# A hybrid encoder block on 8 cores: attention probabilities of every second step multiplied on VectorE instead of GpSimd

### Which function is being tuned?

```python
# B=2, S=4096, D=2048; 8 query heads and 2 key heads of 128; blocks of 128 queries, window 128
h = rms_norm(x, attn_norm_w)
q, k, v, gate_b, gate_c, u = split(h @ w_in)
# banded attention: every block of 128 queries against 3 blocks of keys
scores = einsum(q_block, k_band) * scale + alibi_bias          # outside the window: -1e30
probs  = softmax(concat([scores, sink], -1))[..., :-1]          # the sink only adds to the sum
attn   = einsum(probs.astype(v.dtype), v_band)
conv   = gate_b * dwconv3(gate_c * u, mix_conv_w, mix_conv_b)
x = x + concat([rms_norm(attn), rms_norm(conv)]) @ w_out
h = rms_norm(x, ffn_norm_w)
x = x + (silu(dwconv3(h @ w_gate)) * (h @ w_up)) @ w_down
out = rms_norm(x, final_norm_w)
```

### What does the change do?

In odd steps the multiplication by the reciprocal is issued by VectorE right behind the reciprocal, with a wait for it; it signals a new semaphore, `pnd`. In even steps GpSimd does it as before and signals `pn`. The waits of the transposition, the exponential and the reciprocal count on the one or the other.

```diff
@@ Sems
         self.pn = s("pn")
+        self.pnd = s("pnd")
@@ pool_program
     def probabilities(n):
         hq, i, nq, nk = att(n)
+        if n % 2 == 1:
+            return
         e.wait_ge(s.rcp, n + 1)
@@ pe_program
     def turn(n):
         hq, i, nq, nk = att(n)
-        e.wait_ge(s.pn, n + 1)
+        if n % 2 == 0:
+            e.wait_ge(s.pn, n // 2 + 1)
+        else:
+            e.wait_ge(s.pnd, n // 2 + 1)
@@ act_program
     def exp_scores(n):
         e.wait_ge(s.smin, n + 1)
-        if n >= 2:
-            e.wait_ge(s.pn, n - 1)
+        if n >= 2 and n % 2 == 0:
+            e.wait_ge(s.pn, n // 2)
+        elif n >= 2:
+            e.wait_ge(s.pnd, n // 2)
@@ dve_program
     def reciprocal(n):
         hq, i, nq, nk = att(n)
         e.wait_ge(s.s_exp, n + 1)
-        if n >= 3:
-            e.wait_ge(s.pn, n - 2)
-        e.reciprocal(out=st[0:nq, ST_RCP + n % 3:ST_RCP + n % 3 + 1], in_=st[0:nq, ST_DEN + n % 3:ST_DEN + n % 3 + 1]).then_inc(s.rcp, 1)
+        rcp = st[0:nq, ST_RCP + n % 3:ST_RCP + n % 3 + 1]
+        if n >= 3 and n % 2 == 1:
+            e.wait_ge(s.pn, (n - 3) // 2 + 1)
+        elif n >= 3:
+            e.wait_ge(s.pnd, (n - 3) // 2 + 1)
+        e.reciprocal(out=rcp, in_=st[0:nq, ST_DEN + n % 3:ST_DEN + n % 3 + 1]).then_inc(s.rcp, 1)
+        if n % 2 == 1:
+            if n >= 3:
+                e.wait_ge(s.t_mm, n - 2)
+            e.wait_ge(s.rcp, n + 1)
+            e.tensor_scalar_mul(out=m.pn[n % 3][0:nq, 0:nk], in0=m.pf[n % 2][0:nq, 0:nk], scalar1=rcp).then_inc(s.pnd, 1)
```

### What did one profiled run look like?

The page is one execution under the profiler, slowest core; times in us unless marked ns, Lnnn a source line. Parts: engine busy times, 40 slices in busy tenths (PEclk is TensorE's granted clock), DMA queues, the critical chain, the costliest instruction groups (busy, mean ns, idle before and its releaser), DMA issues.

```text
span 1395.9 us, 21823 instructions; the slowest of 8 cores (1394.3 to 1395.9 us)
## 1 busy us (share of the span) xinstructions
PE 1353.0 (97%) x8373; PEld 794.4 (57%) x8442; DVE 644.4 (46%) x984; ACT 354.4 (25%) x666; POOL 207.5 (15%) x262
## 2 busy tenths in 40 slices
PE   5999998999999999999999999999999999999997
PEld 3667666666666555554455554445555445555467
DVE  4566667645533444443234444224444323444446
ACT  4645655632233311110011111001111000111233
POOL 1125545510010000000000000000000000100142
PEclk9999999999999999999999999999999999999999
DMA  9793332334973744443445443427444333961005
GB/s 222 197 156 63 60 62 47 62 62 99 249 130 52 124 81 76 75 76 57 83 62 102 76 76 61 76 49 117 76 76 76 56 70 65 164 106 31 0 36 207
DMA packets 34645, 126.21 MB, mean 90 GB/s; under 512 B 3944, under 2 KB 4208, under 8 KB 32496
## 3 DMA queue, kind: packets, MB, share of 16 engines
q0 software_dynamic: 23504, 97.37, 42.3%
q1 hardware_dynamic: 11040, 27.45, 5.9%
HBM read 213.78 MB, written 8.39 MB: 159 GB/s over the span
## 4 chain that ended last, share of the span: by engine, by line
PE 88%; DVE 4%; issue 3%; DMA 2%; ACT 2%; SPq 0%; DVEq 0%; ACTq 0%
PE ps L672 22%; PE ps L692 21%; PE ps L712 16%; PE ps L553 12%; PE ps L608 8%; PE ps L751 5%; DMA arena<-xB 1%; DMA arena<-xA 1%; DVE arena L1027 1%; PE ps L529 1%; PE ps L518 1%; PE ps L596 1%; PE ps L581 1%; PE ps L602 0%; DVE arena L1068 0%
## 5 line engine op out<-in xcount | busy, mean ns | idle before, releaser
L672 PE MATMUL ps<-arena 128*128 128x342 bf16 x2112 | 317.2, 308 | 0.0
L692 PE MATMUL ps<-arena 128*128 128x512 bf16 x1364 | 303.8, 379 | 2.5 <-issue 0.2
L672 PEld LDWEIGHTS ps<-arena 128*128 128x128 bf16 x2112 | 205.9, 97 | 110.3
L553 PE MATMUL ps<-arena 128*128 128x342 bf16 (+1 forms) x1536 | 235.7, 308 | 0.1
L692 PEld LDWEIGHTS ps<-arena 128*128 128x128 bf16 x1408 | 137.3, 98 | 163.0 <-issue 0.5
L712 PE MATMUL ps<-arena 128*128 128x512 bf16 x1035 | 227.3, 379 | 1.1
L921 ACT ACTIVATE arena<-arena 128x1024 f32<-128x1024 f32 x44 | 54.6, 1242 | 605.6 <-DVE arena L1148 605.6
L553 PEld LDWEIGHTS ps<-arena 128*128 128x128 bf16 x1536 | 146.1, 97 | 69.0 <-issue 0.4
L712 PEld LDWEIGHTS ps<-arena 128*128 128x128 bf16 x1056 | 103.3, 98 | 124.6
L1171 DVE TENSOR_TENSOR arena<-ps,arena 128x512 f32<-128x512 f32 x96 | 66.5, 693 | 156.4 <-PE ps L712 151.3
L608 PE MATMUL ps<-arena 128*128 128x342 bf16 x768 | 113.9, 308 | 1.5 <-DVE arena L1130 1.0
(11 more groups left out here) (109 smaller groups left out, 1005.5 us busy)
## 6 DMA issues: line engine op xcount, KB each, us to landing
arena<-w_gate POOLq DMA_DIRECT2D x44, 512.0 KB, 6.3
arena<-w_up POOLq DMA_DIRECT2D x44, 512.0 KB, 6.3
arena<-w_down POOLq DMA_DIRECT2D x16, 1408.0 KB, 12.6
arena<-w_in POOLq DMA_DIRECT2D x32, 512.0 KB, 6.3
arena<-xT SPq DMA_DIRECT2D x16, 513.0 KB, 17.8
arena<-w_out POOLq DMA_DIRECT2D x16, 512.0 KB, 6.5
arena<-xB SPq DMA_DIRECT2D x16, 321.0 KB, 17.4
arena<-xA SPq DMA_DIRECT2D x16, 320.0 KB, 15.9
```

The source lines that it names most:

```text
L553: ins = e.matmul(ps[:, bk * 512:bk * 512 + n], lhsT=m.wob[:, (b + 4) % 8, kc, :], rhs=m.h1T[:, kc, c0:c0 + n], start=(kc == 0), stop=(kc = ...
L672: ins = e.matmul(ps[:, (GATE_BANK + k) * 512:(GATE_BANK + k) * 512 + SEG], lhsT=m.gub[:, sl, kc, :], rhs=m.h2T[:, kc, SEG * k:SEG * (k + 1 ...
L692: ins = e.matmul(ps[:, off:off + w], lhsT=m.gub[:, sl, kc, :], rhs=m.h2T[:, kc, cc:cc + w], start=(kc == 0), stop=(kc == 15))
```

### How fast was the old version?

| | |
|---|---|
| time, median of 3 runs | 1398.33 us (1398.2 to 1398.8) |
| profiled execution: its own time | 1396.92 us |
| profiled execution: span of the slowest core | 1395.9 us |
| spans of all 8 cores | 1394.3 to 1395.9 us |
| granted TensorE clock | 0.995 to 0.998 of full speed |
| busy: TensorE, VectorE, ScalarE, GpSimd | 97%, 46%, 25%, 15% |
| 160 to 220 us: the same four, of 60 us | 53.3, 39.3, 37.0, 30.0 us |
| GpSimd's multiply by the reciprocal (L442) | 66 times, 89.4 us, mean 1354 ns |

### What happened to the run time?

About level: a run takes 0.24% more time than it did.

The change makes the kernel slower by a little. Over 11 runs each, the median went from 1398.28 to 1402.2 us; the ratio is 1.0024 with a 95% interval of 1.0015 to 1.0034, which is 2.1 to 4.8 us of 1398.3, or 3.4 us at its middle. (Now and then, with every version, one die runs at a lower clock for most of a run; ratios and the medians of the experiments leave such runs out, and without them the changed kernel's median is 1401.8 us.)

A forecast was written before the change was run, and what follows sets the result against it. TensorE sets the time in the attention steps, its second wait ending a chain through VectorE's taps and ScalarE. Five multiplies of 0.5 us, 2.5 us, less a little for hidden ones: +2.3 us, 1400.6 us; range 1396.0 to 1403.2 us.

The forecast's parts named there:

- TensorE's two waits in each convolution group belong to one chain: Attention steps around VectorE's taps: wait for ScalarE's copy (5.0 us) ends a chain without GpSimd and grows as GpSimd's wait vanishes.
- the first wait vanishes in two groups of five: TensorE's wait for GpSimd's probabilities, 5.6 us over five groups, vanishes in odd steps, but the second grows by as much.
- The size of the multiply: On VectorE in odd attention steps: 0.4 us, between 330 and 551 ns, plus 0.1 us waiting for the reciprocal.
- The multiply ahead of the first tap: On VectorE before a group's first convolution tap: absorbed by that tap's wait for ScalarE, 15.6 us in 8 groups.
- the strongest way to slower: First-tap multiply not hidden and later reciprocals delaying GpSimd's even steps: eight or nine times 0.55 us, to 1403 us; slower 0.30.
- The sum, 2.3 us of longer waits: Attention steps: 2.5 us from five multiplies, less a little for multiplies hidden in the first wait's groups, +2.3 us.
- main term: Multiplies in steps with the second and third tap, one odd step in each group: 5 x 0.5 = 2.5 us.
- VectorE as without idle time inside the chain: VectorE's taps, score additions, minima and three evictions before ScalarE's exponential, convolution output and copy: no idle time between them.
- no change by 0.2%: Whole kernel: 1400.6 us, +2.3 us, counted as within 0.2%; chance 0.60.

### Why was the prediction right, and where it was incomplete?

**The main cause.** The changed kernel took 1402.2 us instead of 1398.28 (ratio 1.0024, 1.0015 to 1.0034) because in five odd steps, one in each of five convolution groups, the multiply by the reciprocal now stands in VectorE's program ahead of the last convolution tap or the row scale and delays them by some 0.5 us. With only these five on VectorE the ratio was 1.0023, with only these five put back to GpSimd 0.9992, and with these five done twice 1.0058. Some half of the loss, 1.6 us, is TensorE waiting longer; the rest is TensorE's granted clock, which in the profiled execution fell to the lower level behind these longer waits on five of eight cores, once or twice, some 1.6 us each time.

**That TensorE's two waits in each convolution group belong to one chain: right.** TensorE waited for GpSimd's probabilities and, some 7 us later, for ScalarE's copy of the transposed ones. The forecast held that the second ends a chain through VectorE's taps and ScalarE in which GpSimd has no part, so that relief at the first is given back at the second. The first wait fell by 1.3 us in all, and the second grew by 2.7. Not all of the 1.3 is the multiplies': in the third group the step waited for stays with GpSimd, and the wait still fell from 1.51 to 1.16 us, by idle time of VectorE that went away (below).

**That the first wait vanishes in two groups of five: wrong, without effect.** The forecast let it go in the two groups where the step waited for is odd. With step 31 on VectorE, TensorE didn't wait for step 31 but for the next, even one, 1.06 us instead of 1.38, and in the other such group 0.82 us instead of 1.21. GpSimd's multiply of step 32 depends on a reciprocal behind VectorE's last tap, just as late.

**The size of the multiply: right.** 0.4 us were forecast from a multiply of 640 values in 551 ns, and 0.1 us, for which no row was named, for the wait on the reciprocal; 384 values took 0.42 us (the mean of 33 is 421 ns), and the row scale started 0.52 us later than before. The multiply ahead of the first tap, the strongest way to slower if it weren't hidden, is hidden as forecast: the tap starts 0.10 to 0.12 us after the end of ScalarE's middle tap, which it waits for, also in the three groups that have such a multiply.

**The sum, 2.3 us of longer waits: its main term right, the net too much.** The main term was five multiplies of 0.5 us each, 2.5 us. Beside the kernel with only these five put back to GpSimd, the chain from the end of ScalarE's middle tap to the end of the second wait is longer by 0.53 to 0.63 us in each of the five groups, 2.8 us in all, and the time from first scores to last values by 2.7 us. Beside the kernel before, the chain grew only by 0.53, 0.18, 0.19, 0.41 and 0.50 us, 1.8 us in all, of which 1.6 us were left from first scores to last values. The forecast read VectorE as without idle time inside the chain. In two groups that was wrong: in the second the first tap started 0.46 us after the middle one's end instead of 0.10, and in the third the addition at the edge of the band 0.46 us after what it needs instead of 0.10. Here is the third group, before and then after (core 0):

```profile
206.14 0.55 DVE L1027 TENSOR_TENSOR arena<-ps,arena 128x384 f32<-128x384 f32 x1
207.15 0.29 DVE L1033 TENSOR_TENSOR arena<-arena 128x129 f32<-128x129 f32 x1 [0.46 <-DVE arena L1027]
...
208.07 0.55 DVE L1035 TENSOR_TENSOR arena<-ps,arena 128x384 f32<-128x384 f32 x1
208.72 0.29 DVE L1041 TENSOR_TENSOR arena<-arena 128x129 f32<-128x129 f32 x1
```

Both idle times, 0.36 us more than usual each, are gone in the changed kernel, in the one with only the five put back and in the one with only the five on VectorE, so it matters little which engine has the other 28. What caused them stays open; the packets of the instruction queue nearest to them begin only after they have ended (0.46 and 0.68 us after, on core 0).

**What was missing: the clock.** The forecast treated a wait as costing its own length, which put the price of a fall of the clock at nothing. Behind the wait of 2.0 us (1.5 before) the next segment took 4.18 instead of 2.51 us at a granted clock that averaged 0.68 in the five microseconds around it. With seven matmuls of no use put into the wait, it was down to 0.97 us, the clock stayed at 1.00, the segment took 2.51 us and the 1.6 us didn't appear in the trace. The time of that kernel, 1401.5 us (ratio 1.0016, 1.0006 to 1.0026), doesn't separate the two by itself; the mean span of its eight cores, averaged over its runs, does better, 1397.9 us beside 1398.9 for the changed kernel and 1396.2 for the kernel before. Whether the clock falls isn't settled by the wait alone: cores with the same wait of 2.0 us, core 0 for one, kept it. The time of a kernel is that of its slowest core, and in the profiled execution five of the eight cores had a fall, the four slowest among them.

So the time, 1400.6 us forecast and 1402.2 measured, fits in the range (1396.0 to 1403.2) partly by luck: the waits were taken 0.7 us too long and the clock was left out, and the two errors worked against each other. The direction and the place were argued rightly; "no change by 0.2%" was given the best chance, and the measured 0.24% lies just beyond.

### What carries over to other kernels?

Before work is moved to the faster engine, ask at each place of its program what stands right behind it: 28 of the 33 multiplies cost nothing that shows (with them alone the ratio was 0.9992), as nothing that TensorE waited for stood right behind them; five stood in the chain of taps that TensorE waited for, and each lengthened it by 0.53 to 0.63 us. A multiply that is 0.8 us faster on the new engine gains nothing where its result wasn't what was waited for last. And where the matrix engine's waits grow, look at the granted clock of the stretch behind them, on every core: the second cost can be as large as the first, and it doesn't show among the waits.

### What did the hardware show that had not been expected?

- TensorE's granted clock fell to the lower level behind single waits of 1.6 to 2.5 us in a stream of matmuls that was otherwise dense, on some cores and not on others with the same wait. In the kernel before, with waits of up to 1.5 us, it didn't fall on any core. Each fall cost 1.6 to 1.7 us on average.
- GpSimd's multiply took 2.05 us instead of 1.23 where it began 0.33 us behind the start of VectorE's tap, and ended 1.11 us after that tap's end; before the change it took 2.07 us beside the same tap. The Trainium skill, "SBUF — State Buffer", section "Who interferes with whom", has the rule: a VectorE instruction with two inputs in SBUF and a GpSimd instruction that reads SBUF share a port, and the one that comes second is blocked until the first is done. The trace agrees, before and after the change.
